# Forward scan of a hybrid SSD block: a new order of the work on each engine, and two PSUM banks taken as one pair

### What does this kernel compute?

```python
def ssd_scan(xdt, dA, Bm, Cm, h0, with_output):
    ...
    st = jnp.einsum('bcsgn,bcsgr,bcsgrp->bcgrpn', Bq, jnp.exp(a_end[:, :, None] - a_cs), xq)
    def step(h, inp):
        s_c, a_c = inp
        return jnp.exp(a_c)[..., None, None] * h + s_c, h
    h_fin, h_in = lax.scan(step, h0, (jnp.moveaxis(st, 1, 0), jnp.moveaxis(a_end, 1, 0)))
    ...
    decay = jnp.exp(jnp.where(lower, seg, -jnp.inf))
    scores = jnp.einsum('bcqgn,bcsgn->bcqsg', Cq, Bq)
    y_diag = jnp.einsum('bcqsg,bcqsgr,bcsgrp->bcqgrp', scores, decay, xq)
    y_off = jnp.einsum('bcqgn,bcgrpn,bcqgr->bcqgrp', Cq, h_in, jnp.exp(a_cs))
    return (y_diag + y_off).reshape(b, L, SSD_HEADS, SSD_HEAD_DIM), h_fin
...
y = rms_norm(y * jax.nn.silu(z), g_ssd)      # both directions added, with the skip term
```

### What does the change do?

On TensorE both state products move behind the third exponent group, the transposes move ahead of it, and the state's new term moves to the end of the chunk; the last chunk's term is no longer formed. The transposes of a chunk now come before the state products of the same turn, and their waits are set anew. On ScalarE the copy of the state to bf16 goes behind the second Exp group and the copy of the transposed output goes between the third and fourth. On VectorE the state's sum goes to the start of the next turn and the scalings of the state products go behind the third group's weights. GpSimd no longer decays the state for the last chunk. PSUM banks 6 and 7 are allocated as one tensor, and VectorE reads both in one instruction of 768 columns where it read each in one of 384.

```diff
@@ -126,7 +126,8 @@
 
     with ExitStack() as st:
         arena = st.enter_context(nc.sbuf_tensor("arena", [128, ARENA], U8))
-        banks = [st.enter_context(nc.psum_tensor("ps%d" % i, [128, 512], F32)) for i in range(8)]
+        banks = [st.enter_context(nc.psum_tensor("ps%d" % i, [128, 512], F32)) for i in range(6)]
+        pair = st.enter_context(nc.psum_tensor("ps67", [128, 1024], F32))
 
         def signal(name):
             return Signal(st.enter_context(nc.semaphore(name)), counts.setdefault(name, {}))
@@ -135,10 +136,13 @@
             return [signal("%s%d" % (name, i)) for i in range(n)]
 
         def PB(i):
-            return banks[i][:, :]
+            return banks[i][:, :] if i < 6 else pair[:, (i - 6) * 512:(i - 5) * 512]
 
         def PBH(i):
-            return banks[i][:, :].bitcast(BF16)
+            return PB(i).bitcast(BF16)
+
+
+        pair384 = pair[:, :].rearrange("p (b c) -> p b c", b=2)[:, :, 0:384]
 
 
         M = Arena(arena, ARENA)
@@ -515,16 +519,16 @@
                 if cc == 14:
                     pool.wait_ge(*ymm.at(12, 3))
                     pool.dma_start(out=wout, in_=wout_d.rearrange("(k p) n -> p k n", p=128)).then_inc(*wo_ld.landed())
-                if cc < NCH:
+                if cc + 1 < NCH:
                     pool_hmul(pool, cc)
-                    if cc + 1 < NCH:
-                        pool_xw(pool, cc + 1, 0, (cc + 1) % 2)
+                if cc + 2 < NCH:
+                    pool_xw(pool, cc + 1, 0, (cc + 1) % 2)
                 if cc > 2:
                     pool.wait_ge(*yva.at(cc - 1))
                     y = yvs[(cc - 1) % 2]
                     pool.tensor_tensor(out=y, in0=y, in1=z_tok[:, cc - 3, :], op=ALU.mult).then_inc(*yz.inc(cc - 1))
                 if cc < NCH:
-                    pool.wait_ge(*off_v.at(cc, 1, 1))
+                    pool.wait_ge(*off_v.at(cc, 1))
                     pool.tensor_tensor(out=t1[cc % 2], in0=t1[cc % 2], in1=t2, op=ALU.add).then_inc(*off_s.inc(cc))
                 if cc > 2:
                     pool_rstdy(pool, cc - 1)
@@ -940,10 +944,10 @@
             if d == 0:
                 pe.wait_ge(*hin.at(cc, 0))
                 pe.wait_ge(*hst.at(cc - 1, 0, 1))
-                if cc > 4:
-                    pe.wait_ge(*ynT.at(cc - 3))
+                if cc >= 4:
+                    pe.wait_ge(*ynT.at(cc - 2))
             else:
-                pe.wait_ge(*off_v.at(cc, 0, 1))
+                pe.wait_ge(*off_v.at(cc, 0))
             hsrc = hF_bf if d == 0 else hinB[:, cc - 2, :]
             for g in range(4):
                 col = (g % 2) * 192
@@ -968,7 +972,11 @@
         def pe_ytr(pe, cc):
             pe.wait_ge(*nrm.at("yn", cc))
             if cc + 2 < NCH:
-                pe.wait_ge(*hst.at(cc + 2, 0, 0))
+                pe.wait_ge(*hst.at(cc + 1, 0, 1))
+            elif cc + 2 == NCH:
+                pe.wait_ge(*off_v.at(cc + 1, 1))
+            else:
+                pe.wait_ge(*ynT.at(cc - 1))
             for j in range(6):
                 ins = pe.transpose(out=PBH(ST0)[:, j * 128:(j + 1) * 128], in_=yn[:, j * 128:(j + 1) * 128], identity=ident)
             ins.then_inc(*ytr.inc(cc))
@@ -980,28 +988,26 @@
             for cc in range(2, NCH + 2):
                 if cc < NCH:
                     pe_expo(pe, cc, 0)
-                    pe_off(pe, cc, 0)
                 if 2 < cc <= NCH:
                     pe_y(pe, cc - 1, 2)
                 if cc < NCH:
                     pe_expo(pe, cc, 1)
-                    pe_off(pe, cc, 1)
                 if 2 < cc <= NCH:
                     pe_y(pe, cc - 1, 3)
+                if cc >= 4:
+                    pe_ytr(pe, cc - 2)
                 if cc < NCH:
                     pe_expo(pe, cc, 2)
                     if cc + 1 < NCH:
                         pe_scores(pe, cc + 1)
-                    pe.wait_ge(*off_v.at(cc, 1, 1))
-                    pe_state(pe, cc, 0, cc % 2, ST0)
+                    pe_off(pe, cc, 0)
                     pe_y(pe, cc, 0)
                     pe_expo(pe, cc, 3)
-                if cc >= 4:
-                    if cc > 4:
-                        pe.wait_ge(*ynT.at(cc - 3))
-                    pe_ytr(pe, cc - 2)
-                if cc < NCH:
+                    pe_off(pe, cc, 1)
                     pe_y(pe, cc, 1)
+                if cc + 1 < NCH:
+                    pe.wait_ge(*off_v.at(cc, 1))
+                    pe_state(pe, cc, 0, cc % 2, ST0)
 
         def pe_out(pe, i):
             if i == 0:
@@ -1246,21 +1252,22 @@
                     act.activation(out=hinB[:, cc - 2, :], in_=hB[(n - 1) % 2], func=AF.Identity).then_inc(*hin.inc(cc, 1))
             for cc in range(2, NCH + 2):
                 if cc < NCH:
-                    act.wait_ge(*hst.at(cc - 1, 0, 1))
-                    if cc > 2:
-                        act.wait_ge(*off_ps.at(cc - 1, 0))
-                    act.activation(out=hF_bf, in_=hF[(cc - 1) % 2], func=AF.Identity).then_inc(*hin.inc(cc, 0))
                     act_expo(act, cc, 0)
                 if cc >= 4:
                     act_yn(act, cc - 2)
                 if cc < NCH:
                     act_expo(act, cc, 1)
+                    act.wait_ge(*hst.at(cc - 1, 0, 1))
+                    if cc > 2:
+                        act.wait_ge(*off_ps.at(cc - 1, 0))
+                    act.activation(out=hF_bf, in_=hF[(cc - 1) % 2], func=AF.Identity).then_inc(*hin.inc(cc, 0))
                     act_expo(act, cc, 2)
+                if cc >= 4:
+                    act_ynT(act, cc - 2)
+                if cc < NCH:
                     act_expo(act, cc, 3)
                 if 2 < cc <= NCH:
                     act_ysq(act, cc - 1)
-                if cc >= 4:
-                    act_ynT(act, cc - 2)
 
         def act_mix_s1(act, i):
             ob = (0, 1) if i % 2 == 0 else (2, 3)
@@ -1506,6 +1513,10 @@
 
         def dve_hadd(dve, cc, d, hs, b0):
 
+            if b0 == ST0:
+                dve.tensor_tensor(out=hs.rearrange("p (b c) -> p b c", b=2), in0=pair384, in1=tmpS.rearrange("p (b c) -> p b c", b=2),
+                                  op=ALU.add).then_inc(*hst.inc(cc, d, 1))
+                return
             for half in range(2):
                 part = slice(half * 384, (half + 1) * 384)
                 dve.tensor_tensor(out=hs[:, part], in0=PB(b0 + half)[:, 0:384], in1=tmpS[:, part], op=ALU.add).then_inc(*hst.inc(cc, d, half))
@@ -1541,12 +1552,9 @@
                 dve.wait_ge(*off_s.at(cc - 1))
             dst = t1[cc % 2] if d == 0 else t2
             dve.wait_ge(*off_ps.at(cc, d))
-            for half in range(2):
-                part = slice(half * 384, (half + 1) * 384)
-                h0_ = 12 * d + 6 * half
-                dve.tensor_tensor(out=dst[:, part].rearrange("p (h d) -> p h d", h=6),
-                                  in0=PB(ST0 + half)[:, 0:384].rearrange("p (h d) -> p h d", h=6),
-                                  in1=bc_last(ea[:, cc, h0_:h0_ + 6], 64), op=ALU.mult).then_inc(*off_v.inc(cc, d, half))
+            decay = ea[:, cc, 12 * d:12 * d + 12].rearrange("p (b h o) -> p b h o", b=2, o=1).to_broadcast([128, 2, 6, 64])
+            dve.tensor_tensor(out=dst.rearrange("p (b h d) -> p b h d", b=2, h=6), in0=pair384.rearrange("p b (h d) -> p b h d", h=6),
+                              in1=decay, op=ALU.mult).then_inc(*off_v.inc(cc, d))
 
         def dve_y(dve, cc):
             dve.wait_ge(*ymm.at(cc, 3))
@@ -1569,16 +1577,17 @@
             dve_hfwd(dve, 0)
             dve_hfwd(dve, 1)
             for cc in range(2, NCH + 1):
+                if 2 < cc < NCH:
+                    dve_hfwd(dve, cc - 1)
                 if cc < NCH:
                     dve_w(dve, cc, 0)
-                    dve_off(dve, cc, 0)
                     dve_w(dve, cc, 1)
-                    dve_off(dve, cc, 1)
                 if cc > 2:
                     dve_y(dve, cc - 1)
                 if cc < NCH:
                     dve_w(dve, cc, 2)
-                    dve_hfwd(dve, cc)
+                    dve_off(dve, cc, 0)
+                    dve_off(dve, cc, 1)
                     dve_w(dve, cc, 3)
 
         def dve_mix_s1(dve, i):
```

### Where does the old version spend its time?

One profiled execution on the slowest core, in us unless ns is written; L12 is line 12 of the kernel. 1 busy time (PEld: TensorE's weight loads), 2 busy tenths in 40 slices (PEclk: granted clock), 3 DMA queues, 4 the chain that ended last, 5 costly groups with the idle time before them and its releaser, 6 DMA issues.

```text
span 1255.3 us, 18063 instructions; the slowest of 8 cores (1248.6 to 1255.3 us)
## 1 busy us (share of the span) xinstructions
PE 1083.6 (86%) x5890; PEld 543.4 (43%) x5972; DVE 452.4 (36%) x792; ACT 385.7 (31%) x756; POOL 281.3 (22%) x346
## 2 busy tenths in 40 slices
PE   1379999998997449999996775999999899999997
PEld 1234555444546334455543332444444344444443
DVE  3242312232222676566563664111110134112034
ACT  3252222211224444555544665211110121111021
POOL 5020000011100665565642000111202141123111
PEclk8599999999997555555556897999999999999999
DMA  9938273165621100000305231575555479688412
GB/s 214 151 103 143 34 135 42 10 79 81 88 25 47 26 1 1 2 1 1 64 6 115 87 92 31 74 90 68 67 71 78 62 127 171 84 115 117 65 37 117
DMA packets 101584, 91.71 MB, mean 73 GB/s; under 512 B 20632, under 2 KB 90904, under 8 KB 101368
## 3 DMA queue, kind: packets, MB, share of 16 engines
q0 software_dynamic: 90240, 55.63, 34.7%
q1 hardware_dynamic: 11256, 34.93, 8.7%
HBM read 137.39 MB, written 8.78 MB: 116 GB/s over the span
## 4 chain that ended last, share of the span: by engine, by line
PE 70%; DMA 8%; ACT 6%; DVE 6%; issue 5%; another core or an unknown queue 3%; POOL 1%; DVEq 0%; ACTq 0%; POOLq 0%; SPq 0%
PE ps L1053 12%; PE ps L1060 11%; PE ps L752 9%; PE ps L1085 6%; PE ps L776 6%; DMA arena<-w_ada 4%; PE ps L925 3%; PE ps L738 3%; PE ps L1101 3%; PE ps L1019 3%; DMA arena<-w_in 3%; PE ps L924 3%; PE ps L950 2%; DVE arena L1511 1%
## 5 line engine op out<-in xcount | busy, mean ns | idle before, releaser
L1053 PE MATMUL ps<-arena 128*128 128x512 bf16 x690 | 166.6, 382 | 5.0 <-SPq L649 3.3
L1060 PE MATMUL ps<-arena 128*128 128x512 bf16 x690 | 165.2, 380 | 1.7 <-DMA arena<-w_up 1.0
L752 PE MATMUL ps<-arena 128*128 128x512 bf16 (+3 forms) x642 | 142.2, 365 | 9.9 <-DMA arena<-w_in 5.4
L1652 DVE TENSOR_TENSOR arena<-arena,ps 128x512 bf16<-128x512 bf16 x88 | 60.5, 688 | 234.5 <-PE ps L1060 234.5
L1318 ACT ACTIVATE arena<-ps 128x512 bf16<-128x512 f32 x88 | 52.5, 597 | 245.0 <-PE ps L1053 245.0
L1085 PE MATMUL ps<-arena 128*128 128x512 bf16 x517 | 117.1, 383 | 4.7 <-DVE arena L1663 3.1
L1053 PEld LDWEIGHTS ps<-arena 128*128 128x128 bf16 x704 | 69.1, 98 | 88.6 <-issue 6.7
L1060 PEld LDWEIGHTS ps<-arena 128*128 128x128 bf16 x704 | 69.0, 98 | 84.8 <-issue 2.5
L776 PE MATMUL ps<-arena 128*128 128x512 bf16 x392 | 95.4, 382 | 6.0 <-DVE arena L1432 6.0
L752 PEld LDWEIGHTS ps<-arena 128*128 128x128 bf16 (+1 forms) x664 | 64.6, 99 | 76.4 <-issue 14.2
L1155 ACT ACTIVATE arena<-ps,arena 128x512 bf16<-128x512 f32 (+1 forms) x70 | 45.0, 645 | 170.6 <-PE ps L776 132.8
(11 more groups left out here) (178 smaller groups left out, 1422.5 us busy)
## 6 DMA issues: line engine op xcount, KB each, us to landing
arena<-x SPq DMA_DIRECT2D x32, 512.0 KB, 3.9
arena<-w_ada POOLq DMA_DIRECT2D x12, 1024.0 KB, 11.7
arena<-w_gate POOLq DMA_DIRECT2D x22, 512.0 KB, 7.4
arena<-w_up POOLq DMA_DIRECT2D x22, 512.0 KB, 9.6
arena<-w_down POOLq DMA_DIRECT2D x44, 256.0 KB, 4.4
out<-arena SPq DMA_DIRECT2D x16, 512.0 KB, 2.7
arena<-w_in POOLq DMA_DIRECT2D x16, 256.0 KB, 10.1
arena<-dftc SPq DMA_DIRECT2D x8, 256.0 KB, 5.9
```

The source lines that it names most:

```text
L752: ins = pe.matmul(PB(pa)[0:wc, 0:ntok], lhsT=w[:, k, 0:wc], rhs=rhs, start=(k == 0), stop=(k == 7))
L1053: ins = pe.matmul(PB(gb), lhsT=wgs[n % 2][:, k, fi * 128:(fi + 1) * 128], rhs=h2T[:, k, tok0:tok0 + 512], start=(k == 0), stop=(k == 7))
L1060: ins = pe.matmul(PB(ub), lhsT=wus[n % 2][:, k, fi * 128:(fi + 1) * 128], rhs=h2T[:, k, tok0:tok0 + 512], start=(k == 0), stop=(k == 7))
L1652: dve.tensor_tensor(out=hT[:, fc, tg * 512:(tg + 1) * 512], in0=sg[tg], in1=PB(1 if tg == 0 else 3), op=ALU.mult).then_inc(*hid.inc(hh, fc ...
```

### What were the times without the change?

| | us |
|---|---|
| time, median of 3 runs (lowest to highest) | 1258.38 (1254.79 to 1308.04) |
| time of the profiled execution | 1256.92 |
| span of its slowest core (core 0) | 1255.3 |
| spans of the eight cores | 1248.6 to 1255.3 |
| TensorE busy, share of the span | 1083.6, 86% |
| VectorE busy | 452.4, 36% |
| ScalarE busy | 385.7, 31% |
| GpSimd busy | 281.3, 22% |

### What was expected?

TensorE's program order was taken to bound the forward scan. Two new waits added 34.7 us; the old wait's 5.9 and the unused product's 0.8 came off: plus 28 us, 1284 us, range 1250 to 1297.

### Faster or slower?

The kernel now needs 2.0% more time.

The changed kernel takes 1.0195 times the time of the kernel before, with an interval of 1.0169 to 1.0222: about 24.5 us more on 1257.35 us. The kernel is slower beyond the interval; whether by more than 2%, the interval leaves open.

The account below looks back on a forecast made before the run.

Parts of the forecast that it names:

- TensorE's program order sets the pace of the scan: Forward scan, about 480 to 665 us: TensorE is busy 19.15 of 20 us at 1.2 GHz, so its order decides.
- the wait of the forward product: Forward scan: TensorE waits for ScalarE to empty the transposed output's bank pair, some 1.3 us, 14 times.
- the wait of the state product: Forward scan: one y group is left to cover VectorE's scaling, so TensorE waits another 1.1 us, 15 times.
- the old wait for the copy of the state: Forward scan, before the first state product: TensorE's 0.42 us wait for ScalarE's copy goes, 14 times, 5.9 us removed.
- the last chunk no longer forms a state product: Last chunk of the forward scan: its unused state product is dropped, 0.8 us removed.
- the delay passes through: Stages after the scan start when it ends, so the scan's plus 28 us reaches the kernel time.
- the strongest way to a faster kernel: Scan clock rises to 2.4 GHz, some 9 us a chunk, kernel about 1210 us; faster by over 2% given 0.14.

### Why was the prediction right?

The main cause: in every full chunk of the scan the new order makes TensorE wait twice for PSUM banks 6 and 7 to be emptied, 0.95 us for ScalarE's copy of the transposed output before the product with the forward state, and 0.84 us for VectorE's scaling before the state product. With both waits taken away by two moves of order (ScalarE's copy ahead of the third Exp group, the state product behind the next chunk's first exponent group), and all else of the change kept, the kernel took 0.995 of the time before (0.9933 to 0.9966) where the change as it stands took 1.0195 (1.0169 to 1.0222), and a chunk took 11.79 us in place of 13.89.

The prediction said that TensorE's program order sets the pace of the scan. The runs bear this out: with both waits gone TensorE was busy 99.91 of 100 us, and the two waits add to a chunk what each took off when it was removed alone.

It priced the wait of the forward product, which after the change stands behind ScalarE's copy of the transposed output, at 1.3 us a chunk. With that copy put ahead of the third Exp group alone, a chunk became 1.11 us shorter and the kernel went to 1.0065 times the time before (1.0038 to 1.0091). The term was too large by 0.2. The forecast's own figures add up to more than it said: the start of the Exp, its length, the copy and the passing on give 570.81 + 0.49 + 0.84 + 0.36 = 572.50, 1.51 us behind the 570.99 at which TensorE was ready; it allowed for a little overlap and took 1.3. In the changed kernel TensorE was ready at 566.31 + 0.40 and started at 567.87, 1.16 us later (the profile counts 0.95 of it as idle, since the recorded end of the scores lies at 566.92). The 0.35 by which this falls short of 1.51 has three parts: the copy took 0.80, not the 0.84 of the copy that it was sized by; its start overlapped the end of the Exp by 0.10 (566.92 against 566.53 + 0.49); and from its end to the product 0.15 us passed, not the 0.36 assumed.

It priced the wait of the state product, with one y group left to hide VectorE's scaling, at 1.1 us. With the state product alone moved behind the next chunk's first exponent group, a chunk became 1.00 us shorter and the kernel went to 1.0101 times the time before (1.0058 to 1.0145). From the backward product to the state product 572.83 - 570.69 = 2.14 us pass where near 2.2 was forecast.

It took the old wait for the copy of the state at 0.42 us; the kernel before needed 12.24 us a chunk and the one without any wait 11.79, so 0.45, with VectorE's joined reading of both banks in it. The change without its two new waits wins about what that wait was priced at, and with TensorE busy 99.91 of 100 us little more is left for another order of the same work at this clock.

It took off 0.8 us because the last chunk no longer forms a state product. That product stood ahead of the last exponent group before (656.61, 0.80 us) and is gone, but no run shows what this alone is worth. What the forecast left out is a loss behind it: from the last exponent group to the last transposes the kernel before needed 669.1 - 658.8 = 10.3 us and the changed one 693.4 - 681.0 = 12.4. The backward product of the last chunk now comes behind its last exponent group, and what follows it hangs on it: VectorE's scaling, then GpSimd's sum of the two state products (L528 before, L532 after), then VectorE's step that takes up the finished output (L1557 before, L1565 after). Before:

```profile
...
659.03 1.81 POOL L528 TENSOR_TENSOR arena<-arena 128x768 f32<-128x768 f32 x1
...
662.47 0.69 DVE L1557 TENSOR_TENSOR arena<-ps,arena 128x512 f32<-128x512 f32 x1 [1.03 <-PE ps L965]
...
```

After:

```profile
...
682.76 0.96 DVE L1556 TENSOR_TENSOR arena<-ps,arena 128x768 f32<-128x768 f32 x1 [1.88 <-PE ps L954]
...
683.63 0.94 DVE L1544 TENSOR_TENSOR arena<-arena,ps 128x768 bf16<-128x768 bf16 x1
...
683.86 1.80 POOL L532 TENSOR_TENSOR arena<-arena 128x768 f32<-128x768 f32 x1 [4.69 <-DVE arena L1556]
...
684.73 0.21 PE L967 MATMUL ps<-arena 128*128 128x64 bf16 x1 [1.11 <-DVE arena L1544]
...
685.84 0.69 DVE L1565 TENSOR_TENSOR arena<-ps,arena 128x512 f32<-128x512 f32 x1 [1.26 <-POOL arena L532]
...
687.98 0.80 PE L981 MATMUL ps<-arena 128*128 128x128 bf16 x6 [2.61 <-ACT arena L1232]
...
```

Before, the sum was done by 660.84, and VectorE waited last for TensorE's y groups. After, the sum ends at 685.66 and is what VectorE waits for last. TensorE's wait of 1.11 us for the weights of the fourth group is also new, but it had ended at 684.73. GpSimd works out the output scale of the chunk before only behind this sum (from 685.75), so that chunk's transposes (687.98) come late too. This is read from the two traces; no run moved the backward product alone. The kernel with both waits gone keeps this tail (664.0 - 651.6 = 12.4 us), and so do the other variants.

In sum, plus 28 us was forecast and about 24.5 measured, the two new waits forecast too long by 0.2 and 0.1 us a chunk. Part of the closeness is luck: from the first to the last exponent group, where the whole forecast lay, the change cost 214.3 - 192.0 = 22.3 us, and the 2.1 us of the tail, which the forecast did not have, made up for some of what was missing. That the delay passes through was right: the output projection starts 23.9 us later and ends 24.0 later.

What the prediction named as the strongest way to a faster kernel, that the new order would let TensorE's clock rise to 2.4 GHz in the scan, did not come: the granted clock stayed at 0.50 (1.2 GHz) in the changed kernel and also in the one whose TensorE no longer waited within the chunks.

### What carries over to other kernels?

Where one in-order engine sets the pace, price a new order by walking its program: at each wait, add up its own work since the instruction that started the other engine, and compare it with that engine's latency, including what stands ahead of the awaited operation in that engine's own program. Here an Exp ahead of a copy cost 1.11 us a chunk and too little work ahead of the state product 1.00, while the wait that the new order was rid of had been 0.45. Walk the last turn by itself as well: there the tail grew by 2.1 us, by the traces through the later backward product, and no sum over chunks contains that. Two moves, with the rest of the order kept, turned the loss into a gain of 0.5% (ratio 0.9933 to 0.9966).

### What did the runs show of the hardware?

With TensorE busy 20.00 of 20 us, and 99.91 of 100, in the scan without the two waits, the granted clock stayed at 0.50 of full speed, that is 1.2 GHz. In the kernel before it was at 0.50 through the scan and still from 670 to 675 us (TensorE busy 1.02 of 5), and rose after the output projection had started at 674.0: a mean of 0.67 from 675 to 680 us (TensorE busy 5.00 of 5), and 1.00, that is 2.4 GHz, from 680 to 700 us (busy 16.65 of 20). The windows of the kernel before, in the columns of those above:

```profile
...
670.00:675.00 5.00, 1.02 (x3) 0.58 (x5) 2.87 (x6) 0.34 (x1) 2.98 (x3) 0.50 0.41 143
675.00:680.00 5.00, 5.00 (x17) 1.84 (x15) 0.69 (x1) 1.02 (x3) 0.00 (x0) 0.67 1.02 185
...
680.00:700.00 20.00, 16.65 (x93) 7.94 (x94) 13.17 (x22) 14.19 (x44) 0.00 (x0) 1.00 0.70 155
...
```

In the scan TensorE does products of 64 to 384 columns, in the projection of 512; why the clock stayed down in the scan no run shows. The Trainium skill, "TensorE: Matmul & The Clock Gate", section "What's actually happening", says that activity releases the throttle, and that the busy state is at 2.4 GHz. This case agrees for the projection; the scan, busy by the profile's records, stayed at 1.2 GHz.

One VectorE instruction read two neighbouring PSUM banks here: 768 columns (384 of each bank) took 0.96 us, and two instructions of 384 took 1.01 in the kernel before.
